# Hybrid encoder layer on eight cores: the first two token blocks by two weight units of V, then by the other two

## The chip, the cores and the metric

The kernel runs on all 8 cores of one Trainium2 chip. Its time is the device time in microseconds of the slowest core. Cores 0 to 3 each hold half of a sequence of 4096 positions, cores 4 to 7 each a sequence of 2048; all run the same program on 2048 own tokens.

## What is computed

One encoder layer, the same for both inputs (cut to what matters here):

```python
h = _rmsnorm(x, rms_gain)
proj = jnp.einsum('bsd,de->bse', h, w_in)
q, k, v, g_a, u_f, g_f = jnp.split(proj, [A, 2 * A, 3 * A, 4 * A, 4 * A + F], axis=-1)
q = _partial_rope(_rmsnorm(q.reshape(B, S, N_HEADS, HEAD_DIM), q_norm_gain))
k = _partial_rope(_rmsnorm(k.reshape(B, S, N_HEADS, HEAD_DIM), k_norm_gain))
attn = _dilated_attention(q, k, v).reshape(B, S, A) * jax.nn.silu(g_a)
four = _fourier_mix(u_f, w_fourier) * jax.nn.silu(g_f)
return x + jnp.einsum('bse,ed->bsd', jnp.concatenate([attn, four], axis=-1), w_out)
```

The model width is 2048, `A` and `F` are 1024, there are 8 heads of 128. What the change touches is the start: the norm of `x` and the columns of `v`.

## The kernel before

**Stages.** First the projections (`proj` in every engine's program), then attention head by head, then the Fourier branch, then the output projection. Results of the projections go to DRAM and come back later.

**Tokens.** A core's tokens are in blocks of 512. A block's x comes in four quarters of 512 features, 1 MB each (`sp_load_x`, L532, issued by SyncE, called SP below). ScalarE squares the 16 pieces of a block, VectorE adds them up, TensorE sums them over the partitions (`pe_x_sum`), ScalarE takes the root, and VectorE writes the normed block to `hTa` in bf16 (`dve_x_norm`, L1301): 16 instructions, and a semaphore (`s_h`) after every fourth, that is, after every quarter of the features. The first 16 quarters have eight buffers, so blocks 0 and 1 have one for each quarter.

**Weights.** `w_in` is cut into units of 256 columns. A unit is 2 MB in f32 and is cast to bf16 on its way, so its transfer is issued by GpSimd (`pool_load_unit`) and runs on a queue of its own. Units 0 to 3 are the columns of V. Unit 0 is asked for when quarter 2 of block 0 has landed, unit 1 behind quarter 3, unit 2 behind quarter 1 of block 1, unit 3 behind quarter 3 of block 1 (`pool_program`, L770).

**Items.** The list `ITEMS` (`make_items`, L86) sets the order of the projection's work for all engines. One V item is 128 tokens by the 512 columns of a pair of units: 16 matmuls of 128x512 into one of four PSUM banks, item n into bank n % 4; ScalarE empties it into one of five buffers `ot` (item n into n % 5), and SP stores it. A buffer is free again when its store has landed. The first 32 items are V's own tokens: before the change, block by block, and within a block four items by units 0 and 1, then four by units 2 and 3. Items 0 to 3 run together, quarter by quarter (`pe_first_items`, L880); from item 4 on one at a time (`pe_item`, L855), each quarter of it waiting for its `s_h`.

**Order of SP's requests at the start** (`sp_program`, L657): x of block 0; some constants; a wait for unit 0 (L667), then x of block 1; a wait for unit 2 (L670), then half of block 2; a wait for unit 3 (L673), then the other half; then the loop over items, which stores them and loads the rest.

**ScalarE's order** (`act_proj`, L1213): it squares quarters 0 to 2 of block 1 ahead of emptying item 0, quarter 3 ahead of item 1, and takes the root of block 1 behind item 3. Block 2 is squared ahead of items 8 to 11, and its root follows item 12.

Of the kernel before, what the change touches and what calls it, by code (L numbers as in the profile page):

```python
# [83 lines left out]


def make_items():  # L86
    items = [Item(j, sub, "own", b) for b in range(4) for j in range(4) for sub in range(2)]
    singles = [Item(u, sub, "own", b) for u in range(4, FIRST_K_UNIT) for sub in range(2) for b in range(4)]
    for n, it in enumerate(singles):
        if n in ROWS_AFTER:  # L90
            block = ROWS_AFTER.index(n)
            items += [Rows("r", block, t) for t in range(8)]
            if block == 0:
                items.append(Rows("x", 0, 0))
        items.append(it)
    for u in range(FIRST_K_UNIT, 24):
        items += [Item(u, sub, where, b) for sub in range(2) for where in UNITS[u][2]
                  for b in range(N_TOKEN_BLOCKS[where])]
    n_act = n_dve = n_qk = n_z = 0
    ot_stores = [0] * NO  # L100
    seen = set()
    for n, it in enumerate(items):
        it.n = n
        it.first = it.unit is not None and it.unit not in seen
        seen.add(it.unit)
        it.ot = n % NO
        it.ot_before = ot_stores[it.ot]
        it.stores = 2 if (it.kind in "kv" and not it.own) else 1
        ot_stores[it.ot] += it.stores
        if it.unit is None and it.z is not None:  # L110
            it.nz = n_z
            n_z += 1
        if it.qk:
            it.q = n_qk
            n_qk += 1
            n_dve += 1
            it.freed = ("dve", n_dve)
        else:
            n_act += 1
            it.freed = ("act", n_act)  # L120
    return items, ot_stores, {"act": n_act, "dve": n_dve}


ITEMS, OT_STORES, N_EV = make_items()
N_IT = len(ITEMS)
N_QK = sum(it.qk for it in ITEMS)
# [165 lines left out]
def build(debug=False):  # L292
# [32 lines left out]
    with ExitStack() as st:  # L325
# [8 lines left out]
        def SBn(stack, name, n, shape, dt):  # L334
            return [SB(stack, "%s%d" % (name, i), shape, dt) for i in range(n)]
# [14 lines left out]
        with ExitStack() as sA:  # L350
# [3 lines left out]
            with ExitStack() as s2:  # L354
# [6 lines left out]
                with ExitStack() as s3:  # L361
                    tP, tM = SBn(s3, "t", 2, [128, 4, 256], BF16)
                    own = SBn(s3, "own", 2, [128, 4, 4, 128], BF16)
# [75 lines left out]
        d_w = [sem("d_w%d" % i) for i in range(NW)]  # L439
# [92 lines left out]
        def sp_load_x(h, block, quarter):  # L532
            n = 4 * block + quarter
            if 8 <= n < 20:
                h.wait_ge(s_h, n - 8 + 1)
            elif 20 <= n < 24:
                h.wait_ge(s_wu, 2 if n < 22 else 3)
            elif n >= 24:
                h.wait_ge(s_h, n - NXQ + 1)
            h.dma_start(out=xq[x_slot(n)][:], in_=x_t[block, quarter].rearrange("p (c t) -> p c t", c=4)  # L540
                        ).then_inc(d_xq[x_slot(n)], 16)
# [81 lines left out]
        def sp_load_head(h, hd):  # L623
            sl = hd % 2
            if hd >= 2:
                h.wait_ge(s_sc, N_BLOCKS * (hd - 1))
                h.wait_ge(s_q16, hd - 1)
            h.dma_start(out=kT[sl][:], in_=KS[hd]).then_inc(d_hk[sl], 16)
            h.dma_start(out=qT[sl][:], in_=QS[hd]).then_inc(d_hq[sl], 16)

        def sp_load_v1(h, pair):
            if pair >= 2:
                h.wait_ge(s_pv, 2 * N_BLOCKS * (pair - 1))
            h.dma_start(out=VB[pair % 2][:, 0:17, :], in_=v_rows(pair, 960, 2176).rearrange("(i p) c -> p i c", p=128)
                        ).then_inc(d_v1[pair % 2], 16)
# [6 lines left out]
        def sp_load_v4(h, pair):  # L642
            for i in range(5):
                sp_load_v4_part(h, pair, i)
# [6 lines left out]
        def sp_load_v16(h, pair):  # L651
            if pair >= 2:
                h.wait_ge(s_pv, 2 * N_BLOCKS * (pair - 1))
            for i in range(2):
                sp_load_v16_part(h, pair, i)

        def sp_program(h):  # L657
            for quarter in range(4):
                sp_load_x(h, 0, quarter)
            h.dma_start(out=ident[:], in_=ident_d).then_inc(d_c, 16)  # L660
            h.dma_start(out=ones[:], in_=ones_d).then_inc(d_c, 16)
            h.dma_start(out=qg_t[:], in_=qg).then_inc(d_c, 16)
            h.dma_start(out=kg_t[:], in_=kg).then_inc(d_c, 16)
            h.dma_start(out=sgn[:], in_=sgn_d).then_inc(d_c, 16)
            h.dma_start(out=onesf[:], in_=onesf_d).then_inc(d_c, 16)
            h.dma_start(out=g16[:], in_=rms_g).then_inc(d_c, 16)
            h.wait_ge(d_w[0], 16)  # L667
            for quarter in range(4):
                sp_load_x(h, 1, quarter)
            h.wait_ge(d_w[2], 16)  # L670
            sp_load_x(h, 2, 0)
            sp_load_x(h, 2, 1)
            h.wait_ge(d_w[3], 16)  # L673
            sp_load_x(h, 2, 2)
            sp_load_x(h, 2, 3)
            sp_proj(h)

            h.wait_ge(s_acc, N_IT)
            h.wait_ge(s_rot, N_QK)
            h.wait_ge(s_evD, N_EV["dve"])  # L680
            h.wait_ge(s_evA, N_EV["act"])
            for o in range(NO):
                h.wait_ge(d_ot[o], 16 * OT_STORES[o])
            h.dma_start(out=gaT[:], in_=GAS[0]).then_inc(d_ga, 16)
            for hd in range(8):
                if hd + 1 < 8:
                    sp_load_head(h, hd + 1)
                if hd % 2 == 0 and hd < 6:
                    pair = hd // 2 + 1
                    sp_load_v1(h, pair)  # L690
                    sp_load_v4(h, pair)
                    sp_load_v16(h, pair)
                if hd == 1:
                    h.wait_ge(s_XR, 1)
                    h.dma_start(out=xr0[0:1, :], in_=US[32, 0:1, :]).then_inc(d_XR, 16)
                if hd == 6:
                    h.dma_start(out=TB[0][:], in_=dft_d[:, 0:16, :]).then_inc(d_TB[0], 16)
                    h.wait_ge(s_pv, 6 * N_BLOCKS)
                    h.dma_start(out=urO[:], in_=US[16:32].rearrange("t p c -> p t c")).then_inc(d_ur[0], 16)
                if hd == 7:  # L700

                    h.wait_ge(s_sc, 7 * N_BLOCKS)
                    h.wait_ge(s_q16, 7)
                    h.dma_start(out=mixF[:], in_=GFS.rearrange("c p k -> p c k")).then_inc(d_mf, 16)
                if hd >= 1:
                    h.wait_ge(s_mixA, hd)
                    h.dma_start(out=gaT[:], in_=GAS[hd]).then_inc(d_ga, 16)

            h.wait_ge(s_pv, 8 * N_BLOCKS)
            h.dma_start(out=TB[1][:], in_=dft_d[:, 16:32, :]).then_inc(d_TB[1], 16)  # L710
            h.dma_start(out=urE[:], in_=US[0:16].rearrange("t p c -> p t c")).then_inc(d_ur[1], 16)
            h.wait_ge(s_nD, 28)
            h.dma_start(out=XT[:], in_=dft_d[:, 48:50, :]).then_inc(d_XT, 16)  # L713
            h.wait_ge(s_Gm, 4)
            for n in range(NX):
                sp_load_xr(h, n)
            h.wait_ge(s_T, 8)
            h.dma_start(out=TB[0][:], in_=dft_d[:, 32:48, :]).then_inc(d_TB[0], 16)

            for n in range(64 + 1):  # L720
                if NX <= n < 64:
                    h.wait_ge(s_yo, n - NX + 1)
                    sp_load_xr(h, n)
                if n >= 1:
                    g, t = (n - 1) // 16, (n - 1) % 16
                    h.wait_ge(s_yo, n)
                    h.dma_start(out=y[128 * t:128 * t + 128, 512 * g:512 * g + 512],
                                in_=yo[(n - 1) % NX][:]).then_inc(d_yo[(n - 1) % NX], 16)
            for i in range(NX):
                h.wait_ge(d_yo[i], 16 * 16)  # L730

        def sp_load_xr(h, n):
            g, t = n // 16, n % 16
            h.dma_start(out=xr[n % NX][:],
                        in_=x_own[128 * t:128 * t + 128, 512 * g:512 * g + 512]).then_inc(d_xr[n % NX], 16)
# [772 lines left out]
        with nc.Block(no_gpsimd_drain=True) as block:  # L1508
            block.tensor(pe_program)
            block.scalar(act_program)  # L1510
            block.vector(dve_program)
            block.gpsimd(pool_program)
            block.sync(sp_program)
# [185 lines left out]
```

## Time and profile before

| | us |
|---|---|
| time before, median of 3 runs | 1328.02 (1327.61 to 1339.98) |
| the profiled execution | 1330.63 |
| its span (slowest core, core 0) | 1329.1 |
| TensorE busy | 1268.4 (95%) |
| VectorE busy | 814.9 (61%) |
| ScalarE busy | 550.5 (41%) |
| GpSimd busy | 301.7 (23%) |

The span is from the first to the last instruction on the slowest core. The granted clock is the mean share of TensorE's full clock that was granted in a stretch: 1.00 is 2.4 GHz, 0.50 is 1.2 GHz. In the rows PE is TensorE, DVE VectorE, ACT ScalarE, POOL GpSimd, SP SyncE; SPq is SP's queue of requests. A row of the timeline has the start, the length, engine and line, the operation, out<-in with its shape, how many (x), and in brackets the idle time before it and what ended it.

### The profile page before, as it was taken

Reading aid. Unit: us, or ns where it says so; the run is one execution under the profiler, and the core shown is the slowest. Engines: PE = TensorE matmul, PEld = TensorE weight load, DVE = VectorE, ACT = ScalarE, POOL = GpSimd, SP = SyncE. Lnnn points to the kernel's source line nnn. Section 1 sums busy time; section 2 is a strip of 40 time slices with the busy share of each in tenths; the row PEclk is TensorE's granted clock in tenths of the full one; section 3 lists DMA queues with packets and bytes.
Section 4 is the critical chain, followed back from the end, with each engine's and each line's share of the span. In section 5 each row is a group of like instructions: output and inputs, shape, how many; then the busy total and the mean of one; then the engine's idle time right before and its main releaser. Section 6 shows DMA issues by size and latency. Waiting matters only on the chain.

```text
span 1329.1 us, 22318 instructions; the slowest of 8 cores (1321.4 to 1329.1 us)
## 1 busy us (share of the span) xinstructions
PE 1268.4 (95%) x6731; PEld 625.3 (47%) x6838; DVE 814.9 (61%) x1144; ACT 550.5 (41%) x971; POOL 301.7 (23%) x220
## 2 busy tenths in 40 slices
PE   0699999999999999999999999999999999999998
PEld 0244444444444444444444444467777544444443
DVE  5637779979797358999820688356767444122121
ACT  3344435454554444444412444378878541000000
POOL 0100000000000006887730577514242300000000
PEclk9899999999999999999999999999999999999999
DMA  9987296424252892533154361186669789555565
GB/s 200 229 273 213 100 302 153 160 68 162 69 162 64 210 193 74 122 84 79 55 126 113 111 155 55 53 239 179 194 191 304 187 201 193 157 153 151 151 152 146
DMA packets 114613, 205.44 MB, mean 155 GB/s; under 512 B 9538, under 2 KB 83012, under 8 KB 102724
## 3 DMA queue, kind: packets, MB, share of 16 engines
q1 hardware_dynamic: 108708, 169.92, 41.8%
q0 software_dynamic: 5792, 34.10, 16.0%
q8 instruction: 61, 1.00, 0.3%
q14 instruction: 52, 0.43, 0.1%
HBM read 187.74 MB, written 50.33 MB: 179 GB/s over the span
## 4 chain that ended last, share of the span: by engine, by line
PE 85%; DMA 6%; DVE 4%; SPq 2%; issue 2%; ACT 0%; DVEq 0%; ACTq 0%; POOLq 0%
PE ps_pacc L875 33%; PE ps_py L1145 17%; PE ps_pacc L871 12%; PE ps_pacc L900 8%; PE ps_psc L987 3%; PE ps_pnum L1022 3%; PE ps_psc L983 3%; PE ps_pden L1024 3%; DMA sb_wbf<-w_in 2%; DMA sb_xq_t<-x_t 2%; SPq L713 2%; PE ps_pss L966 1%; DMA sb_TB<-dft 1%; PE ps_pt L1055 1%; DMA sb_xq<-x_t 1%
## 5 line engine op out<-in xcount | busy, mean ns | idle before, releaser
L875 PE MATMUL ps_pacc<-sb_hTa,sb_wbf 128*128 128x512 bf16 x2004 | 449.7, 379 | 2.4 <-issue 0.2
L875 PEld LDWEIGHTS ps_pacc<-sb_hTa,sb_wbf 128*128 128x128 bf16 x2048 | 200.4, 98 | 241.9 <-issue 0.8
L1506 DVE TENSOR_TENSOR sb_yo<-ps_py,sb_xr 128x512 f32<-128x512 f32 x64 | 44.3, 692 | 172.1 <-PE ps_py L1145 112.0
L765 POOL TENSOR_TENSOR sb_t<-sb_ot,sb_cosT 64x512 f32<-64x512 bf16 x80 | 114.5, 1431 | 52.5 <-DVE sb_ot L1439 36.0
L745 POOL DMA_DIRECT2D sb_wbf<-w_in x24 | 13.3, 557 | 490.5 <-PE ps_pacc L875 337.2
L1299 DVE TENSOR_TENSOR sb_xacc<-sb_xacc,sb_sqb 128x512 f32<-128x512 f32 x140 | 96.9, 692 | 40.3 <-ACT sb_sqb L1159 27.6
L1264 ACT ACTIVATE sb_PT<-ps_psc 128x512 bf16<-128x512 f32 x192 | 108.5, 594 | 29.5 <-PE ps_psc L987 29.4
L1145 PE MATMUL ps_py<-sb_wo,sb_mixA 128*128 128x512 bf16 x503 | 119.8, 379 | 0.5
L1145 PE MATMUL ps_py<-sb_wo,sb_mixF 128*128 128x512 bf16 x500 | 119.3, 379 | 0.6
L768 POOL TENSOR_TENSOR sb_ot<-sb_t 64x512 bf16<-64x512 f32 x80 | 101.9, 1274 | 77.1 <-DVE sb_t L1451 76.7
L1196 ACT ACTIVATE sb_sq<-ps_pacc 128x512 bf16<-128x512 f32 x80 | 47.8, 597 | 147.7 <-PE ps_pacc L875 144.0
L1203 ACT CAST sb_ot<-ps_pacc 128x512 bf16<-128x512 f32 x80 | 46.5, 586 | 147.9 <-PE ps_pacc L871 85.8
L871 PE MATMUL ps_pacc<-sb_wbf,sb_hTa 128*128 128x512 bf16 x448 | 99.6, 385 | 6.7 <-DMA sb_wbf<-w_in 6.7
L1451 DVE TENSOR_TENSOR sb_t<-sb_ot,sb_sinT 32x512 f32<-32x512 bf16 x80 | 102.2, 1278 | 1.1
L1159 ACT ACTIVATE sb_sqb<-sb_xq 128x512 f32<-128x512 f32 x144 | 79.4, 621 | 32.8 <-DMA sb_xq<-x_t 28.2
L1450 DVE TENSOR_TENSOR sb_t<-sb_ot,sb_sinT 32x512 f32<-32x512 bf16 x80 | 88.4, 1105 | 6.5 <-DMA sb_sinT<-rope 4.0
L1145 PEld LDWEIGHTS ps_py<-sb_wo,sb_mixA 128*128 128x128 bf16 x512 | 50.1, 98 | 60.4
L1145 PEld LDWEIGHTS ps_py<-sb_wo,sb_mixF 128*128 128x128 bf16 x512 | 50.1, 98 | 60.4
L1205 ACT ACTIVATE sb_ot<-ps_pacc 128x512 bf16<-128x512 f32 x64 | 37.9, 596 | 95.0 <-PE ps_pacc L875 83.1
L871 PEld LDWEIGHTS ps_pacc<-sb_wbf,sb_hTa 128*128 128x128 bf16 x448 | 44.3, 99 | 63.6 <-issue 13.0
L1439 DVE SCALAR_TENSOR_TENSOR sb_ot<-ps_pacc,sb_qg_t,sb_rs 128x512 bf16<-128x512 f32 x32 | 24.0, 751 | 81.4 <-ACT sb_rs L1240 81.4
L983 PE MATMUL ps_psc<-sb_mk,sb_ident 128*128 128x512 bf16 x182 | 69.0, 379 | 1.9 <-ACT sb_ot L1205 0.9
(131 smaller groups left out, 1775.4 us busy)
## 6 DMA issues: line engine op xcount, KB each, us to landing
sb_xq<-x_t SPq DMA_DIRECT2D x36, 1024.0 KB, 11.2
sb_wbf<-w_in POOLq DMA_DIRECT2D x24, 1024.0 KB, 12.0
sb_xr<-x_own SPq DMA_DIRECT2D x64, 256.0 KB, 4.7
y<-sb_yo SPq DMA_DIRECT2D x64, 256.0 KB, 3.1
VR<-sb_ot SPq DMA_DIRECT2D x64, 128.0 KB, 2.5
sb_xq<-w_u SPq DMA_DIRECT2D x8, 1024.0 KB, 9.0
KS<-sb_ot SPq DMA_DIRECT2D x64, 128.0 KB, 2.3
sb_kT<-KS SPq DMA_DIRECT2D x8, 1024.0 KB, 8.6
```

The lines of the kernel that those rows point to most:

```text
L765: h.tensor_tensor(out=t1[p][:], in0=ot[it.ot][0:64, :], in1=cosT[:, tsl], op=ALU.mult).then_inc(s_t1, 1)
L768: h.tensor_tensor(out=ot[it.ot][0:64, :], in0=t1[p][:], in1=t2[p][:], op=ALU.add).then_inc(s_rot, 1)
L871: m = h.matmul(pacc[a][:].rearrange("p (u e) -> p u e", u=2), lhsT=src[:, c, 128 * it.tile:128 * it.tile + 128], rhs=wbf[:, s0:s0 + 2, c, ...
L875: m = h.matmul(pacc[a][:], lhsT=wbf[:, sl, c, 128 * it.sub:128 * it.sub + 128], rhs=src[:, c, :], start=c == 0, stop=c == 15)
L900: m = h.matmul(acc.rearrange("p (u e) -> p u e", u=2), lhsT=lhsT(c), rhs=wbf[:, side:side + 2, c, :], start=c == 0, stop=c == 15)
L983: h.matmul(psc[n % NPS][:], lhsT=ident[:], rhs=mk[:, block["mask"]:block["mask"] + 512], start=True, stop=False)
L1145: m = h.matmul(py[n % 4][:], lhsT=(mixA if c < 8 else mixF)[:, c % 8, 128 * t:128 * t + 128], rhs=wt[:, c, :], start=c == 0, stop=c == 15)
L1159: h.activation(out=sqb[m % NSQ][:], in_=xq[x_slot(n)][:, m % 4, :], func=AF.Square).then_inc(s_xs, 1)
L1264: h.activation(out=PT[n % NP][:], in_=psc[n % NPS][:], func=AF.Exp, scale=ATT_SCALE).then_inc(s_pt, 1)
L1299: h.tensor_tensor(out=xacc[:], in0=xacc[:], in1=sqb[m % NSQ][:], op=ALU.add).then_inc(s_xh, 1)
L1450: h.tensor_tensor(out=t2[it.q % NS][0:32, :], in0=ot[it.ot][32:64, :], in1=sinT[32:64, tsl], op=ALU.mult)
L1451: h.tensor_tensor(out=t2[it.q % NS][32:64, :], in0=ot[it.ot][0:32, :], in1=sinT[0:32, tsl], op=ALU.mult).then_inc(s_t2, 1)
```

## The change

The order of the first 32 items is built from a list of pairs (block, pair of units). Before: block 0 by pair 0, block 0 by pair 1, block 1 by pair 0, and so on. After: block 0 by pair 0, block 1 by pair 0, block 0 by pair 1, block 1 by pair 1; blocks 2 and 3 as before. So items 4 to 7 are now block 1 by units 0 and 1, and items 8 to 11 block 0 by units 2 and 3. And SP waits for unit 1 instead of unit 0 before it asks for block 1's x.

```diff
 def make_items():
-    items = [Item(j, sub, "own", b) for b in range(4) for j in range(4) for sub in range(2)]
+    first = [(b, p) for p in range(2) for b in range(2)] + [(b, p) for b in (2, 3) for p in range(2)]
+    items = [Item(2 * p + i, sub, "own", b) for b, p in first for i in range(2) for sub in range(2)]
...
             h.dma_start(out=g16[:], in_=rms_g).then_inc(d_c, 16)
-            h.wait_ge(d_w[0], 16)
+            h.wait_ge(d_w[1], 16)
             for quarter in range(4):
                 sp_load_x(h, 1, quarter)
             h.wait_ge(d_w[2], 16)
```

## Rows read from the trace of the kernel before

**Rows 1.** The page, part 1: busy time, share of the span, instructions.

```profile
PE 1268.4 (95%) x6731; PEld 625.3 (47%) x6838; DVE 814.9 (61%) x1144; ACT 550.5 (41%) x971; POOL 301.7 (23%) x220
```

**Rows 2.** The timeline of TensorE on core 0, from 22 us.

```profile
35.29 16.49 PE L887 MATMUL ps_pacc<-sb_wbf,sb_hTa 128*128 128x512 bf16 x64 [10.93 <-DMA sb_wbf<-w_in]
54.36 2.04 PE L846 MATMUL ps_pss<-sb_xacc,sb_onesf 128*128 128x512 f32 x2 [2.58 <-DVE sb_xacc L1299]
63.10 33.51 PE L871 MATMUL ps_pacc<-sb_wbf,sb_hTa 128*128 128x512 bf16 x144 [6.69 <-DMA sb_wbf<-w_in]
```

**Rows 3.** The chain of waits up to 150 us: start, us, what.

```profile
28.55 21.65 DMA sb_xq_t<-x_t
...
50.72 12.03 DMA sb_wbf<-w_in
```

**Rows 4.** The timeline: requests issued by SP and GpSimd on core 0.

```profile
1.06 2.46 SPq L540 DMA_DIRECT2D sb_xq<-x_t  x4
...
27.11 0.90 SPq L540 DMA_DIRECT2D sb_xq<-x_t  x2
28.06 1.00 SPq L540 DMA_DIRECT2D sb_xq_t<-x_t  x2
...
40.63 0.53 POOL L745 DMA_DIRECT2D sb_wbf<-w_in  x1 [21.49 <-DMA sb_xq<-x_t]
...
52.74 11.09 SPq L540 DMA_DIRECT2D sb_xq<-x_t  x4
...
63.92 6.13 SPq L576 DMA_DIRECT2D VR<-sb_ot  x5
```

**Rows 5.** Queues, 27 to 31.5 us: packets, MB, share (q0 weights, q1 SP).

```profile
q0 software_dynamic: 86, 0.70, 100.0%
```

**Rows 6.** Queues, 33.5 to 35.3 us.

```profile
q0 software_dynamic: 11, 0.00, 0.3%
```

**Rows 7.** Queues, 31.5 to 34.9 us.

```profile
q1 hardware_dynamic: 88, 0.72, 58.4%
q0 software_dynamic: 39, 0.19, 36.1%
```

**Rows 8.** Queues, 0 to 2.5 us.

```profile
q1 hardware_dynamic: 6, 0.05, 16.6%
```

**Rows 9.** Queues, 35 to 43 us.

```profile
q1 hardware_dynamic: 385, 2.77, 99.5%
```

**Rows 10.** The timeline of VectorE and ScalarE on core 0, 58 to 83 us.

```profile
58.05 5.39 DVE L1316 SCALAR_TENSOR_TENSOR sb_hTa<-sb_xq,sb_g,sb_rstd 128x512 bf16<-128x512 f32 x8 [3.83 <-ACT sb_rstd L1172]
...
63.35 5.38 DVE L1316 SCALAR_TENSOR_TENSOR sb_hTa<-sb_xq_t,sb_g,sb_rstd 128x512 bf16<-128x512 f32 x8
...
69.07 0.59 ACT L1203 CAST sb_ot<-ps_pacc 128x512 bf16<-128x512 f32 x1 [11.20 <-PE ps_pacc L871]
81.29 1.64 ACT L1203 CAST sb_ot<-ps_pacc 128x512 bf16<-128x512 f32 x3 [11.63 <-DMA VR<-sb_ot]
```

**Rows 11.** Windows: stretch, us, PE busy (count), granted clock, DMA share, GB/s.

```profile
63.10:66.00 2.90, 2.90 (x7) 0.50 1.01 203
...
69.00:75.00 6.00, 6.00 (x29) 1.00 0.98 287
```

**Rows 12.** The cores: span and mean granted clock.

```profile
core 4: 1322.4 us, clock 0.996
...
core 7: 1321.4 us, clock 0.996
```

**Rows 13.** The timeline of TensorE on cores 4 and 7: the same stretch.

```profile
57.34 33.49 PE L871 MATMUL ps_pacc<-sb_wbf,sb_hTa 128*128 128x512 bf16 x144 [5.04 <-DMA sb_wbf<-w_in]
...
58.07 33.47 PE L871 MATMUL ps_pacc<-sb_wbf,sb_hTa 128*128 128x512 bf16 x144 [5.79 <-DMA sb_wbf<-w_in]
```

**Rows 14.** Queues, 44.5 to 50 us.

```profile
q0 software_dynamic: 105, 0.86, 93.0%
q1 hardware_dynamic: 32, 0.13, 9.6%
```

## Prediction

> **What bounds the kernel now.** I read the page first, for the engine that carries the span: TensorE is busy for 1268.4 of 1329.1 us [rows 1], so a time can only change much where it stands still. Then TensorE's timeline [rows 2] to find where that is. The reader is to see three pieces: the first four items from 35.29 us, two matmuls of the sum of squares at 54.36 us, and from 63.10 us a stretch that no longer breaks. Before 63.10 us it stood for 35.29 - 2.04 = 33.3 us at the front, then 2.58 us ahead of the sum and 6.69 us behind it; the change touches the last two only. The chain of waits in order of time [rows 3] says what they hang on: block 1's x, asked for at 28.55 us (last quarter) and in place at 28.55 + 21.65 = 50.20 us; that lets GpSimd ask for unit 3 at 50.72 us, which is in place 12.03 us later, at 62.75 us; 0.35 us later TensorE starts.
>
> The queues' rows [rows 4] give the order in which things are asked for. Block 1's x goes out at 27.11 us, when unit 0 has landed; unit 2 at 40.63 us, behind the second quarter of it; block 2's x at 52.74 us, behind unit 2; the stores of V start only at 63.92 us, behind the waits of SP for units 2 and 3. So the stage is a chain of transfers, each released by one before.
>
> **What the change does to it.** Two edits. The list of items puts block 1 by units 0 and 1 (four items) ahead of block 0 by units 2 and 3. SP's one wait before block 1's x becomes a wait for unit 1.
>
> *Nothing is added or removed in work*: the same 32 V items, 16 matmuls each, the same transfers and stores, the same five output buffers in the same rotation. Items 0 to 3 and 12 to 31 are the same as before; item 8 is now the first that needs units 2 and 3. At the old pace it would start four items behind item 4, after both have landed; the units' lateness is hidden, at nothing.
>
> *The later request.* In the trace block 1's x is asked for at 27.11 to 29.06 us, but its queue moved nothing up to 31.5 us: the weight queue had the engines to 100.0% [rows 5]. Asking early bought little, and the transfers are one line of work in which only a gap costs. What is the gap? Unit 1's data is over by 33.5 us: from there to 35.3 us its queue moved 11 packets with 0.00 MB [rows 6]. TensorE started at 35.29 us; what was missing until then were these small packets, which shared the engines with x. Without x I take 33.5 us for the landing. Bounds: above, 35.29 us, if nothing is gained; below, the weight queue's own rate, 0.70 MB in 4.5 us or 0.156 MB per us [rows 5], for the 0.19 MB that were left at 31.5 us [rows 7], 1.2 us, so 32.7 us. From SP's issue to the first bytes: the kernel's first request goes out at 1.06 us, and 0.05 MB have moved by 2.5 us [rows 4, 8], so at most 1.4 us, and I take that. The first bytes of block 1's x then move at 34.9 us. By that time the trace had moved 0.72 MB of it [rows 7], and its full rate is 2.77 MB in 8.0 us, 0.346 MB per us [rows 9]. The delay is 0.72 / 0.346 = 2.1 us. With the bounds of the landing: 34.1 us gives (0.72 - 0.8 x 0.346) / 0.346 = 1.3 us; 36.7 us gives (0.72 + 1.8 x 0.346) / 0.346 = 3.9 us. I take 2.1 us.
>
> *What is queued behind it.* SP's wait holds up block 2's x, all x behind it and the V stores; GpSimd asks for units 2, 3 and 4 behind quarters of block 1. All of it moves by the same 2.1 us. The stores matter: ScalarE waited 11.63 us, up to 81.29 us, for the store of item 0 before it could empty item 5 [rows 10], and item 9 needs that bank. Moved by 2.1 us, to 83.4 us, against a TensorE stretch moved by at least as much (below), it stays hidden as now. Its cover is thin: item 9 begins four items behind item 5, 64 x 0.207 = 13.2 us [rows 11] after 69.0 us, at 82.2, 0.9 us behind that wait. A stretch moved by less than 2.1 - 0.9 = 1.2 us would meet it, and move by 1.2 us after all.
>
> *Block 1 is now needed at once.* The norm of block 1 on VectorE ran from 58.05 to 63.35 + 5.38 = 68.73 us in 16 pieces, a quarter each 2.67 us [rows 10]. Before, block 1 was first needed at item 8, and items 4 to 7 hid the norm. Now item 4 reads it: it can start at 58.05 + 2.67 + 2.1 = 62.8 us, hardly earlier than the 63.10 us of before, and then runs at VectorE's pace. Its last four matmuls come when the last quarter is there, 68.73 + 2.1 = 70.83 us. Matmuls took 2.90 / 7 = 0.41 us at granted clock 0.50 (1.2 GHz) and 6.00 / 29 = 0.207 us at 1.00 (2.4 GHz) [rows 11], so four take 1.7 or 0.8 us; in the middle item 4 ends at 72.1 us. Before, ScalarE emptied it at 69.07 us [rows 10], so it ended at 69.0 us. The rest of the stretch starts 3.1 us later.
>
> *The clock behind it.* TensorE's first matmuls after the 6.69 us of standing ran at 0.50, those behind item 4 at 1.00 [rows 2, 11]: item 4 took 69.0 - 63.10 = 5.9 us, where 16 x 0.207 = 3.3 would do, 2.6 us more. In the new order item 4 works in pieces of 1.7 us (at the low clock) out of 2.67. No row shows whether the clock rises in such work after a fall. If it does, item 5 pays nothing; if not, it pays the 2.6 us that item 4 paid before. I take the half, 1.3 us, and keep 0 and 2.6. The Trainium skill, "TensorE: Matmul & The Clock Gate", section "Loop structure matters more than you think", says that matmuls with a long wait between them leave the engine cold; by it the sum would be 3.1 + 2.6 = 5.7 us.
>
> *The sum*: 3.1 + 1.3 = 4.4 us later. Does it reach the end? The cores show it. On core 0 the stretch starts at 63.10 us in a span of 1329.1; on core 4 at 57.34 us in 1322.4, on core 7 at 58.07 in 1321.4 [rows 2, 12, 13]: 1266.0, 1265.1 and 1263.3 us remain, whatever the start. A late start is not made up. Against the profiled execution (1330.63 us, span 1329.1) the sum gives 1335.0; that execution lies 2.6 us above the median of the runs, 1328.02, and against the median it gives 1332.4 us.
>
> **Rivals.**
> *A: nothing moves.* If unit 1 frees the engines early enough and the clock rises inside item 4, block 1 is late by under 1 us and the stretch by 0.5 to 1.3: 1328.5 to 1329.3, with the store's wait as the floor. For it: the x queue stood until 31.5 us anyway. Against it: even with no delay the norm's end plus 0.8 us lies at 69.5, behind 69.0.
>
> *B: faster* (the other side of the forecast). Unit 2 meets the end of block 1: from 44.5 to 50 us weights had 93.0% of the engines, and the last 0.13 MB of x took until 50.20 us [rows 14], 0.4 us of work at its own rate. Started together on idle engines, all 16 may finish x before unit 2 comes. The last quarter would then land near 47.5 instead of 52.3 us, and item 4 end 4.8 us earlier than forecast: 72.1 - 4.8 = 67.3, a gain of 1.7 us, 1326.3. It decides if the quarter lands before 52.3 - 3.1 = 49.2 us with the clock up. Against: unit 2 is asked for behind the same quarter and comes 2.1 us later too, so it meets the same rest.
>
> *C: the request's delay counts in full.* The landing at 33.5 us is 6.4 us behind SP's old start at 27.1. If block 1 is late by that and not by 2.1, item 4 ends 7.4 us later, with the clock 8.7: 1336.7; with the landing at 35.29, 1338.5. Against it: the queue of x had moved nothing by 31.5 us [rows 5]. The Trainium skill, "DMA: Bandwidth & Descriptors", section "Rules for kernel authors", speaks for it: ask for a transfer early and wait for it late; a request behind another's landing is the opposite. The trace bears it out in part: 0.72 MB had moved by 34.9 us.
>
> **The numbers.** Chances: the forecast (1329.5 to 1335.5) 0.64, A 0.13, B 0.10, C 0.10, another 0.03. The predicted time is 1332.4 us. The range reaches from B at 1326.3 to short of C's far end: 1326 to 1338. A measurement of this kernel tells about 1% from no change, 13.3 us. A gain of that size would need more than all 9.3 us in which TensorE stood between items 3 and 4; a loss of that size, C's far end (10.5 us) and a further stall of 3. So faster by over 1% gets 0.01 and slower 0.02 out of the 0.03, slower 0.02 more out of C, and within 1% the other 0.95.
>
> **What would show it.** In the changed profile: SP issues block 1's x near 33.5 us; its first bytes near 34.9 us; its last quarter near 52.3 us; VectorE's norm of it from 60.2 us; TensorE starts item 4 near 62.8 us with gaps of about 1 us at each quarter; its eviction near 72.2 us, and no gap behind it. The clock row of items 4 and 5 settles the 1.3 us. The prediction is wrong if the last quarter lands before 49.2 us (B), if x starts behind 37 us (C), if a gap opens at item 8 or 9 (units 2 and 3, or the stores), or if the 1263 to 1266 us behind the start change.

## The result, and the profile after it

Over 20 runs of each the changed kernel took 1338.03 us in the median (1336.27 at the fastest) and the kernel before 1329.86 us (1327.61). The ratio of runs side by side is 1.0055, 95% interval 1.0040 to 1.0069: 0.0055 x 1329 = 7.3 us slower. That is within the 1% of no change, and in the direction that was forecast, where 4.4 us were expected. The medians differ by more, 8.2 us, since they also take in runs in which the cores of one die had a lower clock and took longer.

The profiled execution took 1336.27 us, its slowest core is core 1. The page's first line answers to [rows 1]. TensorE is busy for 9.7 us more in a span that is 5.6 us longer, but the two lines can't be set against each other: with the same 6838 weight loads (PEld) there are 6731 records of matmuls before and 6838 here. Whether the loss is standing or slower matmuls has to be read from the timeline.

```profile
PE 1278.1 (96%) x6838; PEld 625.5 (47%) x6838; DVE 803.8 (60%) x1144; ACT 550.3 (41%) x971; POOL 297.4 (22%) x220
```

The timeline of TensorE on core 1, which answers to [rows 2]:

```profile
33.35 16.76 PE L888 MATMUL ps_pacc<-sb_wbf,sb_hTa 128*128 128x512 bf16 x64 [8.66 <-DMA sb_wbf<-w_in]
56.44 2.05 PE L847 MATMUL ps_pss<-sb_xacc,sb_onesf 128*128 128x512 f32 x2 [6.33 <-DVE sb_xacc L1300]
63.02 1.87 PE L872 MATMUL ps_pacc<-sb_wbf,sb_hTa 128*128 128x512 bf16 x4 [4.53 <-DVE sb_hTa L1317]
65.67 1.86 PE L872 MATMUL ps_pacc<-sb_wbf,sb_hTa 128*128 128x512 bf16 x4 [0.78 <-DVE sb_hTa L1317]
68.32 1.87 PE L872 MATMUL ps_pacc<-sb_wbf,sb_hTa 128*128 128x512 bf16 x4 [0.79 <-DVE sb_hTa L1317]
70.97 31.40 PE L872 MATMUL ps_pacc<-sb_wbf,sb_hTa 128*128 128x512 bf16 x132 [0.78 <-DVE sb_hTa L1317]
102.20 1.02 PE L847 MATMUL ps_pss<-sb_xacc,sb_onesf 128*128 128x512 f32 x2
```

The long stretch of before is now broken three times at its start: item 4 comes in four pieces, each released by VectorE's norm (L1317), no longer by a unit's transfer. The useful mark is the last row, the sum of block 2 behind item 12. It ran at 96.44 us on the slowest core before and runs at 102.20 us here, 5.8 us later; from there to the span's end are 1232.7 us before and 1232.5 us now. What was lost was lost ahead of it.

The requests on core 1, which answer to [rows 4]:

```profile
33.19 0.80 SPq L541 DMA_DIRECT2D sb_xq<-x_t  x2
34.03 2.42 SPq L541 DMA_DIRECT2D sb_xq_t<-x_t  x2
44.76 0.53 POOL L746 DMA_DIRECT2D sb_wbf<-w_in  x1 [25.81 <-DMA sb_xq<-x_t]
52.81 0.53 POOL L746 DMA_DIRECT2D sb_wbf<-w_in  x1 [7.52 <-DMA sb_xq_t<-x_t]
```

and ScalarE and VectorE, which answer to [rows 10]:

```profile
52.42 2.19 ACT L1160 ACTIVATE sb_sqb<-sb_xq_t 128x512 f32<-128x512 f32 x4 [2.23 <-DMA sb_xq_t<-x_t]
...
60.13 5.39 DVE L1317 SCALAR_TENSOR_TENSOR sb_hTa<-sb_xq,sb_g,sb_rstd 128x512 bf16<-128x512 f32 x8 [3.83 <-ACT sb_rstd L1173]
...
72.92 0.59 ACT L1204 CAST sb_ot<-ps_pacc 128x512 bf16<-128x512 f32 x1 [12.96 <-PE ps_pacc L872]
82.43 1.07 ACT L1204 CAST sb_ot<-ps_pacc 128x512 bf16<-128x512 f32 x2 [8.92 <-DMA VR<-sb_ot]
```

On this core the steps stand nearly where they were forecast: the request at 33.19 us (33.5), the last quarter squared from 52.42 us (52.3), the norm from 60.13 us (60.2), item 4 from 63.02 us (62.8), its eviction at 72.92 us (72.2). That hides a miss, since the forecast was made on core 0 of before, which had been late already. The granted clock in windows on core 1, which answers to [rows 11]:

```profile
63.00:65.67 2.67, 1.87 (x5) 0.50 1.02 230
...
70.97:73.00 2.03, 2.03 (x5) 0.50 0.90 295
73.00:75.00 2.00, 2.00 (x6) 0.50 1.03 336
75.00:77.00 2.00, 2.00 (x7) 0.61 0.99 344
77.00:80.00 3.00, 3.00 (x16) 1.00 0.97 403
```

The granted clock is 0.50 (1.2 GHz) through all of item 4, in pieces of 1.87 us with 0.78 us between them, and rises only within item 5.

The queue's rows on core 1 show the gap. This is SP's queue from 33 to 36 us, then from 38 to 46 us:

```profile
q1 hardware_dynamic: 15, 0.12, 16.5%
...
q1 hardware_dynamic: 308, 2.24, 98.8%
```

Nothing moved on this core between 33 and 35.5 us, on any queue; the first row's 0.12 MB are those of the last half microsecond. After that x moves 2.24 MB in 8 us with the engines full, where it had moved 2.77 MB in 8 us before [rows 9]. The kernel before has a row like this one, for block 0's x from 5 to 13 us on core 0, when all cores load at a time:

```profile
q1 hardware_dynamic: 302, 2.21, 100.6%
```

All eight cores together tell what core 1 alone does not. The cores go in pairs, (0, 1), (2, 3), (4, 5), (6, 7): in each pair one is behind from block 0's load on, and which one it is differs between executions. From the views of the cores, of the requests and of TensorE, means over the four later and the four earlier cores (us):

| | before: later (0, 2, 5, 6) | after: later (1, 2, 5, 7) | before: earlier | after: earlier |
|---|---|---|---|---|
| unit 3 asked for (block 1 landed some 0.5 us before) | 49.6 | 53.5 | 47.7 | 49.1 |
| sum of block 2 | 95.1 | 102.1 | 92.1 | 97.7 |
| span | 1327.6 | 1333.9 | 1323.1 | 1327.2 |

Block 1 comes 3.9 us later on the later cores and 1.4 us later on the others. The time is that of the slowest core, so the later cores count.

The lower rate does not come of a start on idle engines alone. On core 0, the earlier of its pair, x starts on idle engines too (asked for at 32.09 us, first bytes at 33.0 us). SP's queue from 35 to 43 us, the stretch of [rows 9], on core 0 and then on core 1:

```profile
q1 hardware_dynamic: 378, 2.74, 100.7%
...
q1 hardware_dynamic: 267, 2.05, 92.5%
```

It is so in all four pairs: 2.74 to 2.96 MB on the earlier core, 2.03 to 2.14 MB on the later. From 39 to 43 us all eight cores move little, 0.92 to 1.26 MB each, where the later cores of before moved 1.34 to 1.44.

### The profile page after: what moved, and what is told of

Its sections match the earlier page's. It is cut to its first block, busy times and chain, and to the rows that moved or that the text cites. A ratio compares the mean times of both kernels' runs of the same rounds, so it can differ in the third digit from the quotient of the medians.

```text
span 1334.7 us, 22425 instructions; the slowest of 8 cores (1324.1 to 1334.7 us)
## 1 busy us (share of the span) xinstructions
PE 1278.1 (96%) x6838; PEld 625.5 (47%) x6838; DVE 803.8 (60%) x1144; ACT 550.3 (41%) x971; POOL 297.4 (22%) x220
## 4 chain that ended last, share of the span: by engine, by line
PE 85%; DMA 6%; DVE 5%; SPq 2%; issue 2%; ACT 0%; DVEq 0%; ACTq 0%; POOLq 0%
PE ps_pacc L876 33%; PE ps_py L1146 17%; PE ps_pacc L872 11%; PE ps_pacc L901 8%; PE ps_pnum L1023 3%; PE ps_psc L988 3%; PE ps_pden L1025 3%; PE ps_psc L984 3%; SPq L714 2%; DMA sb_xq_t<-x_t 1%; PE ps_pss L967 1%; DMA sb_xq<-x_t 1%; DMA sb_wbf<-w_in 1%; DMA sb_TB<-dft 1%; PE ps_pt L1056 1%
## 5 line engine op out<-in xcount | busy, mean ns | idle before, releaser
L766 POOL TENSOR_TENSOR sb_t<-sb_ot,sb_cosT 64x512 f32<-64x512 bf16 x80 | 110.3, 1378 | 49.4 <-DVE sb_ot L1440 36.0
L872 PE MATMUL ps_pacc<-sb_wbf,sb_hTa 128*128 128x512 bf16 x448 | 103.1, 393 | 6.9 <-DVE sb_hTa L1317 6.9
L1452 DVE TENSOR_TENSOR sb_t<-sb_ot,sb_sinT 32x512 f32<-32x512 bf16 x80 | 93.1, 1164 | 1.1
L1160 ACT ACTIVATE sb_sqb<-sb_xq 128x512 f32<-128x512 f32 x144 | 78.9, 620 | 36.2 <-DMA sb_xq<-x_t 33.6
L1451 DVE TENSOR_TENSOR sb_t<-sb_ot,sb_sinT 32x512 f32<-32x512 bf16 x80 | 86.3, 1079 | 3.5 <-DMA sb_sinT<-rope 1.0
L872 PEld LDWEIGHTS ps_pacc<-sb_wbf,sb_hTa 128*128 128x128 bf16 x448 | 44.5, 100 | 67.0 <-issue 18.1
L984 PE MATMUL ps_psc<-sb_mk,sb_ident 128*128 128x512 bf16 x192 | 72.8, 379 | 0.9 <-ACT sb_ot L1206 0.9
```

What stands on the lines that cost most here:

```text
L766: h.tensor_tensor(out=t1[p][:], in0=ot[it.ot][0:64, :], in1=cosT[:, tsl], op=ALU.mult).then_inc(s_t1, 1)
L872: m = h.matmul(pacc[a][:].rearrange("p (u e) -> p u e", u=2), lhsT=src[:, c, 128 * it.tile:128 * it.tile + 128], rhs=wbf[:, s0:s0 + 2, c, ...
L984: h.matmul(psc[n % NPS][:], lhsT=ident[:], rhs=mk[:, block["mask"]:block["mask"] + 512], start=True, stop=False)
L1160: h.activation(out=sqb[m % NSQ][:], in_=xq[x_slot(n)][:, m % 4, :], func=AF.Square).then_inc(s_xs, 1)
L1451: h.tensor_tensor(out=t2[it.q % NS][0:32, :], in0=ot[it.ot][32:64, :], in1=sinT[32:64, tsl], op=ALU.mult)
L1452: h.tensor_tensor(out=t2[it.q % NS][32:64, :], in0=ot[it.ot][0:32, :], in1=sinT[0:32, tsl], op=ALU.mult).then_inc(s_t2, 1)
```

## The experiments

Two theories were to be told apart, and their shares: the later request (a gap in the transfers), and the new order (item 4 at VectorE's pace, with a low clock behind it). The ratios below are against the kernel before, with runs of it beside them.

**The order alone.**

```diff
-            h.wait_ge(d_w[1], 16)
+            h.wait_ge(d_w[0], 16)
```

> The new order of items alone: SP still waits for unit 0 before block 1's x. Theory (the change has two separate costs: block 1's x asked for too late, and item 4 bound to VectorE's norm with TensorE's clock low behind it): block 1's norm starts as in the kernel before; item 4 ends at the norm's end plus 1.9 us, item 5 pays 1 to 2 us of low clock; 2.5 to 4 us slower than before, so 1.002 to 1.003, about half of the change's 1.0055. Rival (all of the loss comes from the later request): 1.000. Rival (all comes from the order): 1.005 to 1.006.

Measured: 1.0043, interval 1.0018 to 1.0069. The timeline of TensorE on its slowest core, core 4:

```profile
59.17 1.86 PE L872 MATMUL ps_pacc<-sb_wbf,sb_hTa 128*128 128x512 bf16 x4 [4.53 <-DVE sb_hTa L1317]
...
67.12 32.30 PE L872 MATMUL ps_pacc<-sb_wbf,sb_hTa 128*128 128x512 bf16 x132 [0.79 <-DVE sb_hTa L1317]
99.25 1.02 PE L847 MATMUL ps_pss<-sb_xacc,sb_onesf 128*128 128x512 f32 x2
```

Item 4 starts 4 us earlier than in the changed kernel, at 59.17, and even earlier than the 63.10 us of before, and still the sum of block 2 comes later than the 96.44 us of before. Block 1 was there in time (unit 3 asked for at 48.0 us on the later cores, 49.6 before). The cost is VectorE's pace and the clock: 132 matmuls took 32.30 us, where 132 x 0.217 (27.79 / 128, the stretch behind it) is 28.7. The later cores' spans grew by 3.4 us, to 1331.0, in this execution; the ratio makes it 5.7 us (0.0043 x 1329). The rival that the request is all of it falls. The other one, that the order is all of it, is not excluded by the times, as the intervals of 1.0043 and 1.0055 overlap; the traces speak against it: the sum of block 2 comes at 98.0 us in the mean of the later cores here and at 102.1 us with both parts.

**The wait alone.**

```diff
-            h.wait_ge(d_w[0], 16)
+            h.wait_ge(d_w[1], 16)
```

in the old order of items.

> SP's later wait alone, in the old order of items. Theory: the DMA engines stand still between the last bytes of unit 1 and the first of block 1's x, some 2.4 us, and are partly empty before it; block 1's x, unit 2 and unit 3 land 3 to 4 us later and TensorE's long stretch, which starts when unit 3 lands, with them: 1.0025 to 1.003. Rival (the transfers are one line of work and unit 1 lands earlier by what x loses): 1.000 to 1.001.

Measured: 1.0023, interval 1.0007 to 1.0039. Requests and TensorE on its slowest core, core 5:

```profile
33.35 0.80 SPq L540 DMA_DIRECT2D sb_xq<-x_t  x2
53.96 0.53 POOL L745 DMA_DIRECT2D sb_wbf<-w_in  x1 [9.02 <-DMA sb_xq_t<-x_t]
57.60 2.05 PE L846 MATMUL ps_pss<-sb_xacc,sb_onesf 128*128 128x512 f32 x2 [6.29 <-DVE sb_xacc L1299]
67.19 35.09 PE L871 MATMUL ps_pacc<-sb_wbf,sb_hTa 128*128 128x512 bf16 x144 [7.55 <-DMA sb_wbf<-w_in]
```

Here the stretch still starts with unit 3, and unit 3 comes late because block 1 came late: asked for at 53.3 us on the later cores, 49.6 before. Their spans grew by 3.6 us, to 1331.2, those of the earlier cores by 1.3. The two parts add up to 1.0066 against 1.0055 measured together, within the intervals.

**TensorE kept busy.** The changed kernel with matmuls that no one reads, 24 ahead of block 1's sum, 20 behind it, 6 ahead of each later quarter of item 4:

```diff
             pe_first_items(h)
+            pe_keep_busy(h, 24)
             pe_x_sum(h, X_ROOT[NA - 1])
+            pe_keep_busy(h, 20)
...
                 if c % 4 == 0:
+                    if it.n == NA and c > 0:
+                        pe_keep_busy(h, 6)
                     h.wait_ge(s_h, 4 * block + c // 4 + 1)
```

> The changed kernel with extra matmuls that keep TensorE working where it stood: 24 ahead of block 1's sum, 20 behind it, 6 ahead of each later quarter of item 4. They write a bank that nothing reads before it is written anew, so the output stays. Theory (the low clock behind the standing engine costs the sum 1 us, item 4's last quarter 1 us and item 5 about 1 to 2 us): the granted clock stays at 1.00 through items 4 and 5, 3 to 4 us faster than the change: 1.0025 to 1.0035 against the kernel before. Rival (what counts is when block 1 is normed, the clock hides behind VectorE's pace): no gain, 1.005 to 1.006.

Measured: 1.0041, interval 1.0026 to 1.0057. The timeline of TensorE on core 2, its slowest:

```profile
57.20 1.10 PE L847 MATMUL ps_pss<-sb_xacc,sb_onesf 128*128 128x512 f32 x2 [2.12 <-DVE sb_xacc L1309]
...
62.82 1.02 PE L879 MATMUL ps_pacc<-sb_wbf,sb_hTa 128*128 128x512 bf16 x4 [0.21 <-DVE sb_hTa L1326]
63.68 1.46 PE L858 MATMUL ps_pz<-sb_wbf,sb_hTa 128*128 128x512 bf16 x6
...
70.77 28.65 PE L879 MATMUL ps_pacc<-sb_wbf,sb_hTa 128*128 128x512 bf16 x132 [0.33 <-DVE sb_hTa L1326]
99.26 1.02 PE L847 MATMUL ps_pss<-sb_xacc,sb_onesf 128*128 128x512 f32 x2
```

and the windows from 62.8 to 73 us:

```profile
62.80:70.70 7.90, 6.95 (x30) 1.00 1.02 216
70.70:73.00 2.30, 2.23 (x11) 1.00 0.90 242
```

The clock stays up, and the 132 matmuls take 28.65 instead of 31.40 us: 2.75 us between two kernels whose item 4 starts within 0.2 us of one another. They take 28.65 us on all eight cores here, 29.98 to 31.46 us in the changed kernel, 30.7 in the mean: the clock behind the norm (in item 4's last quarter and item 5) costs 2.1 us in the mean over the cores, 1.3 to 2.8 from core to core. By the times it is 1.9 us against the change (0.0014 of 1329), less than the 3 to 4 expected, and the intervals overlap; the trace shows it, the times alone would not.

**Units 2 and 3 later.** The changed kernel, with

```diff
-            h.wait_ge(d_xq[5], 16)
+            h.wait_ge(d_xq[7], 16)
             pool_load_unit(h, 2)
-            h.wait_ge(d_xq[7], 16)
             pool_load_unit(h, 3)
```

> The changed kernel, with units 2 and 3 asked for only when the last quarter of block 1's x has landed. Theory: unit 2 meets the end of block 1's x; without it the last quarter lands some 4 us earlier, at 48 to 49 us on most cores instead of 52 to 53.6, and TensorE's stretch starts 4 us earlier, while units 2 and 3 land by 62 to 66 us, long before item 8: 1.002 to 1.003 against the kernel before, 3 to 5 us faster than the change. Rival (the last quarter is late for another reason, or the stores, now behind later units, hold item 9): no gain on the change, 1.005 or more.

Measured: 1.0040, interval 1.0022 to 1.0059; an interval that overlaps that of the change. By the traces unit 2 does meet the end of block 1: on the later cores units 2 and 3 are asked for, behind block 1's last quarter, at 50.7 us in the mean, unit 3 of the changed kernel at 53.5, so block 1 lands 2.8 us earlier, not 4. The sum of block 2 comes only 1.1 us earlier (101.0 against 102.1). And the same with SP's wait for unit 0:

> The new order, SP's wait for unit 0 as before, and units 2 and 3 asked for only behind block 1's last quarter. Theory (costs of the change: late and slow block 1, its tail under unit 2, item 4 at VectorE's pace with a low clock): the first two go, the last quarter lands at 45.5 to 47 us instead of 48 to 53, so TensorE's stretch starts 2 to 3 us earlier than with the order alone: 1.000 to 1.002. Rival (only the order counts): 1.0043 as with the order alone.

Measured: 1.0029, interval 1.0020 to 1.0038, above the 1.000 to 1.002 of the theory. Requests, ScalarE and TensorE of the second one on core 5, a later core:

```profile
46.05 1.05 POOL L746 DMA_DIRECT2D sb_wbf<-w_in  x2 [27.12 <-DMA sb_xq_t<-x_t]
...
48.50 2.19 ACT L1159 ACTIVATE sb_sqb<-sb_xq_t 128x512 f32<-128x512 f32 x4
...
52.53 1.10 PE L846 MATMUL ps_pss<-sb_xacc,sb_onesf 128*128 128x512 f32 x2 [2.01 <-DVE sb_xacc L1299]
...
66.11 16.19 PE L871 MATMUL ps_pacc<-sb_wbf,sb_hTa 128*128 128x512 bf16 x68 [0.78 <-DVE sb_hTa L1316]
...
83.06 1.56 ACT L1203 CAST sb_ot<-ps_pacc 128x512 bf16<-128x512 f32 x3 [14.41 <-DMA VR<-sb_ot]
83.89 13.97 PE L871 MATMUL ps_pacc<-sb_wbf,sb_hTa 128*128 128x512 bf16 x64 [1.59 <-ACT sb_ot L1203]
```

Block 1 does land earlier, as the theory has it: units 2 and 3 are asked for at 46.0 us in the mean of the later cores, unit 3 at 48.0 with the order alone. But item 4 starts hardly earlier for it, at 58.5 us in the mean of these cores, 58.8 with the order alone. ScalarE squares the last quarter only behind emptying item 0, at 48.50 us on core 5 though it had landed by 46, and the sum (52.53 us), the norm and item 4 follow from there. And on two of the four later cores a new wait came in. The stores stand behind units 2 and 3 on SP, so the store of item 0 landed later, ScalarE emptied item 5 at 83.06 us, and TensorE stood 1.59 us ahead of item 9 (1.74 us on core 2). In the run with SP's later wait it stood 0.39 us there on core 1, at 87.44 us. The prediction had named this cover as thin.

**No wait at all.** The new order, with SP's wait taken out:

```diff
-            h.wait_ge(d_w[1], 16)
             for quarter in range(4):
                 sp_load_x(h, 1, quarter)
```

> The new order with no wait at all before block 1's x: it is asked for right behind block 0's. Theory: the engines never stand; block 1's x and units 0 and 1 land together by 45 to 47 us instead of 35 and 52 us. TensorE starts later, at about 46 us, but then has both blocks and runs on: 32 items of 3.45 us and 5 us of low clock and sums end at some 161 us, where the kernel before ended V at 164.9 us: 3 to 4 us faster than before, 0.997. Rival (early work lost is lost: items 0 to 3 start 11 us later and the stretch with them): slower than the changed kernel, 1.006 or more.

Measured: 1.0100, interval 1.0072 to 1.0128; the theory was wrong. ScalarE and TensorE on core 7, its slowest:

```profile
43.09 16.62 PE L887 MATMUL ps_pacc<-sb_wbf,sb_hTa 128*128 128x512 bf16 x64 [19.30 <-DMA sb_wbf<-w_in]
57.21 0.59 ACT L1203 CAST sb_ot<-ps_pacc 128x512 bf16<-128x512 f32 x1 [11.10 <-PE ps_pacc L887]
61.72 1.65 PE L846 MATMUL ps_pss<-sb_xacc,sb_onesf 128*128 128x512 f32 x2 [2.02 <-DVE sb_xacc L1299]
67.90 1.87 PE L871 MATMUL ps_pacc<-sb_wbf,sb_hTa 128*128 128x512 bf16 x4 [4.53 <-DVE sb_hTa L1316]
```

Units 0 and 1 now share the engines with x (the weights had 56 to 60% of them from 20 to 50 us on the eight cores), and the first items start at 43.09 instead of some 33 us. ScalarE squares the last quarter of block 1 only behind emptying item 0 (57.21 us), whenever it landed, so the sum, the norm and item 4 come behind all of the first items. An order written for one arrival held back another. So the 1.0100 is not the early request's alone: a run below asks as early, in the old order, squares block 1 ahead of emptying item 0, and measured 0.9998.

**Three attempts at a better start.** In the first, block 1's x goes right behind block 0's, unit 0 behind its third quarter, units 1 and 2 behind its fourth, unit 3 behind unit 0, and squares, sum and root of block 1 come ahead of the first items; in the old order, then in the new one.

> Old order of items; block 1's x asked for right behind block 0's with no wait, units 0 to 3 behind its third quarter, and block 1's squares, sum and root ahead of the first items. Theory (the transfers are the limit and only their order decides what TensorE finds): units 0 and 1 land near 45 us with both blocks normed, unit 3 near 58; TensorE starts near 45 us and does not stand again: V ends at 45 + 2.6 + 32 x 3.45 + 3 sums of 0.86 = 160.6 us instead of 164.9: 3 to 5 us faster than before, 0.9965 to 0.998. Rival (the 16 us that TensorE worked before 52 us are lost): 1.003 or slower.

> The same as the run before with the new order of items. Theory: with both blocks normed before units 0 and 1 land, the new order needs units 2 and 3 only 14 us later than the old one, and both have landed by then in either order: the same time as the run with the old order within 0.15%, 0.9965 to 0.998. Rival (unit 3 lands after 61 us and holds the old order): the new order is faster than the old one by the difference.

Measured: 1.0037, interval 1.0023 to 1.0050, and 1.0041, interval 1.0027 to 1.0055. With both blocks normed ahead, the two orders cost the same, as expected. But TensorE does not start at 45 us. TensorE and VectorE of the first on core 2:

```profile
37.70 11.04 DVE L1300 TENSOR_TENSOR sb_xacc<-sb_xacc,sb_sqb 128x512 f32<-128x512 f32 x14
...
48.89 2.04 PE L844 MATMUL ps_pss<-sb_xacc,sb_onesf 128*128 128x512 f32 x2 [24.18 <-DVE sb_xacc L1300]
50.72 15.05 PE L885 MATMUL ps_pacc<-sb_wbf,sb_hTa 128*128 128x512 bf16 x64
```

VectorE adds block 1's squares only when block 0's norm is written, to 48.7 us, and the sum, now ahead of the first items, holds them to 50.72 us. That wait was put there by the experiment.

The next keeps the old order of sums, asks for x without a wait, for unit 3 right behind unit 2, and squares all of block 1 ahead of emptying item 0:

> Old order of items; block 1's x asked for with no wait, unit 3 right behind unit 2 (both behind block 1's second quarter), block 1's squares all ahead of emptying item 0. Theory (what counts is when unit 3 and the norm of block 1 are there, and that the transfers never stand): unit 1 lands near 43 us, items 0 to 3 run from 43 to 59.5 us, unit 3 lands near 57 and block 1 is normed as item 8 comes; TensorE does not stand behind 43 us and V ends at some 160 us instead of 165: 0.996 to 0.998. Rival (VectorE's norm of block 1, released by a sum that sits behind items 0 to 3, holds item 8): 0.999 to 1.001.

Measured: 0.9998, interval 0.9981 to 1.0014. TensorE on core 7, its slowest:

```profile
41.82 16.72 PE L885 MATMUL ps_pacc<-sb_wbf,sb_hTa 128*128 128x512 bf16 x64 [18.11 <-DMA sb_wbf<-w_in]
59.96 17.43 PE L869 MATMUL ps_pacc<-sb_wbf,sb_hTa 128*128 128x512 bf16 x80 [0.57 <-DMA sb_wbf<-w_in]
77.77 13.97 PE L869 MATMUL ps_pacc<-sb_wbf,sb_hTa 128*128 128x512 bf16 x64 [0.38 <-ACT sb_ot L1201]
```

TensorE starts later and then hardly stands (0.57 and 0.38 us). The sum of block 2 comes at 91.4 us in the mean of all cores, 93.6 before, but the times show no gain that can be told from none. The number is the rival's, its reason is not: TensorE does not stand ahead of item 8. The last one asks for units 2 and 3 ahead of block 1's x, squares block 1 later on ScalarE, and has its sum behind item 6:

> Old order of items and old request of block 1's x; units 2 and 3 asked for right behind units 0 and 1, so ahead of block 1's x; block 1's sum moved behind item 6 on TensorE and its root ahead of emptying item 5 on ScalarE. Theory (in the old order the units are needed first, block 1 only at item 8): items 0 to 3 run as before to 52 us, unit 3 lands near 55, items 4 to 7 follow to 70 us, block 1 lands near 59 and is normed by 76 us; item 9 starts some 5 us earlier than before: 0.9955 to 0.9975. Rival (block 1 lands late in its share of the engines and item 8 waits as long as item 4 did before): 0.999 to 1.002.

Measured: 1.0048, interval 1.0028 to 1.0068: the rival's reason, at more than its 0.999 to 1.002. ScalarE and TensorE on core 3, its slowest:

```profile
62.83 2.19 ACT L1156 ACTIVATE sb_sqb<-sb_xq_t 128x512 f32<-128x512 f32 x4 [4.77 <-DMA sb_xq_t<-x_t]
...
73.42 1.02 PE L869 MATMUL ps_pacc<-sb_wbf,sb_hTa 128*128 128x512 bf16 x4 [0.49 <-DVE sb_hTa L1315]
76.07 1.02 PE L869 MATMUL ps_pacc<-sb_wbf,sb_hTa 128*128 128x512 bf16 x4 [1.63 <-DVE sb_hTa L1315]
```

Block 1 lands near 62.8 us, and now item 8 walks at VectorE's pace, as item 4 did. Ahead of item 4 TensorE stood 2.4 to 5.0 us on the eight cores for ScalarE, which now squares quarters of block 1 between emptying items 0 to 3; that wait, too, was put there by the experiment. None of the kernels beats the one before.

## Why the prediction was right, and where it was not

*The direction and the two costs held.* Nothing in the work changed, and the two costs that were named are the two that the runs show apart: the later request (1.0023 alone) and item 4 at VectorE's pace with the clock behind it (1.0043 alone). The rival of a gain, B, fell: unit 2 costs the end of block 1 2.8 us on the later cores, but it does so in the changed kernel too, as the prediction argued against B. Rival A, that nothing moves, fell with both parts alone above 1. Units 2 and 3 did hide, and the stores hid as forecast in the changed kernel: no gap at items 8 and 9 on core 1. The remainder behind the start held too, 1232.5 us from block 2's sum to the end, 1232.7 before.

*The later request was mis-sized.* It was put at 2.1 us; block 1 landed 3.9 us later on the later core of each pair, 1.4 us on the other. Two terms of it failed, both on the later cores. From the request to the first bytes it was not 1.4 us but 2.1 to 2.4 (33.19 to 35.6 us on core 1); on the earlier cores it was 0.9 us, so there 1.4 was enough. And x did not move at 0.346 MB per us: from 38 to 46 us it moved 2.24, 2.41, 2.38 and 2.29 MB on the later cores (1, 2, 5, 7), which is 0.28 to 0.30; on the earlier cores it held in the mean, 0.34 to 0.37 from 35 to 43 us. A row with the lower rate stood in the trace of before, block 0's x, 2.21 MB in 8 us on core 0. The 3.9 us were the upper bound of the term, for another reason (a late landing of unit 1, which was in fact seen at 33.19 us on core 1). And it is luck that core 1's steps fell where they were forecast: core 0 of before asked for unit 3 1.1 us behind the mean of the later cores, core 1 after 0.7 us ahead of its mean, and these 1.8 us are what the term was short by.

*The clock came out in the mean, by a guess; item 4's last quarter was mis-sized.* For the clock behind item 4 the half of 2.6 us was taken, 1.3, between two cases of which neither came: the clock rose within item 5. (The 2.6 us were read somewhat high. The 0.207 us for a matmul come from a window that 29 matmuls touch; 128 in a row took 27.79 us, 0.217 each.) The whole cost behind the norm was 1.3 to 2.8 us, 2.1 in the mean, and of it 1.87 - 1.02 = 0.85 us lie in item 4's last quarter (if it took 1.87 us, as the three ahead of it; four matmuls with the clock up took 1.02). That leaves some 1.25 us for item 5 in the mean over the cores, 0.5 to 2.0 from core to core, and 1.9 on core 1: near the half in the mean, on the core that ended last more. The last quarter itself was put at the middle of the two clocks, 1.25 us; at 1.87 that is 0.6 us short. The Trainium skill, "TensorE: Matmul & The Clock Gate", section "Loop structure matters more than you think", had it that matmuls with a long wait between them leave the engine cold. The trace agrees: behind 4.53 us of standing item 4 began at 0.50, and it was still there behind pieces of 1.87 us with waits of 0.78 us. The full 2.6 us that the prediction priced by it did not come for item 5.

*One core stood for eight.* Core 0 of before had the latest unit 3 of all (TensorE's stretch from 63.10 us, the other later cores from 59.84 to 62.07). So on core 0 the order cost least, and the others caught up with it: the order's part was forecast as 1.0 + 1.3 = 2.3 us, and alone it added 3.4 us to the later cores' spans (5.7 us by the ratio). In the forecast's own terms the step that failed is the start of item 4. It was put at 0.3 us earlier than before; on the later cores it came 2.2 us later in the mean (63.7 us against 61.5). From there to block 2's sum these cores took 38.4 us, against 33.6 before: 4.8 us more, where the forecast, 3.4 for item 4 and 1.3 for the clock, had 4.7. The whole came out at 7.3 us instead of 4.4. Added to the 1328.02 us of the forecast that is 1335.3 us, the upper end of its 1329.5 to 1335.5; the wider range held rival C's size, though not for C's reason, and the measured median, 1338.03, lies at its very edge.

*What stays open.* Why the later core of a pair gets its first bytes later and moves less than its partner, and why all eight cores moved less from 39 to 43 us, was not tried. Core 1's engines were full (98.8%) while they moved less, so a packet took longer; more the rows do not say.

## What to carry to other kernels

A request that is held back until another transfer has landed can cost more than the wait: here a gap until its first bytes, 0.9 us on one core of a pair and 2.1 to 2.4 on the other, and on that other core a slower transfer behind it. Before an item is moved ahead, look at what makes its input: an engine that had written it under other work now sets the pace, and TensorE, worked in such pieces behind a stall, had the low clock here and took it along into the next item. And size such a step on all cores, since the one that ends last may be another one after the change.

## What the runs showed of the hardware

On core 1 of the changed kernel the granted clock fell while TensorE stood ahead of block 1's sum (0.70 in the mean from 50.20 to 56.44 us, 0.50 from there) and was still 0.50 behind four pieces of 1.87 us with gaps of 0.78 us. With 6 matmuls in each gap, and others ahead, it was 1.00 throughout on core 2, and item 4's pieces took 1.02 or 1.03 us on all eight cores. In the last run item 8 began at the full clock, in pieces of 1.02 us with waits of 1.63 us, and the clock fell in such work on all eight cores: the second piece was slower already on cores 2, 4, 5 and 6 (1.74 to 1.87 us), the third on cores 0, 1 and 7, and on core 3 the clock fell only behind the third (0.64 from 79.74 to 81.37 us, 0.50 behind it).

Two cores of a pair did not get their transfers alike: in the changed kernel unit 3 was asked for, some 0.5 us behind block 1's landing, at 49.1 us in the mean of the earlier cores and at 53.5 us on the later, a difference of 4.4 us, where it was 1.9 us before. And asking early is no remedy by itself: block 1's x asked for at 9 us instead of 27 landed no sooner (in the run without a wait unit 3 was asked for at 49.9 to 53.9 us on the eight cores, in the kernel before at 45.6 to 50.7), since the units in the other queue took their share of the engines meanwhile.
